# Cached attention: scores 512 columns wide, from eight slots of turned keys

### What does this kernel compute?

```python
def fox_sample(q, k, v, logf, k_past, v_past, lf_past):   # 8 sequences, 8 queries, 4 heads of 64, 2048 past keys
    suffix = (lax.cumsum(lf_past, axis=1, reverse=True) - lf_past).transpose(0, 2, 1)
    cn = jnp.cumsum(logf, axis=1).transpose(0, 2, 1)
    lp = jnp.einsum('bqhd,bkhd->bhqk', q, k_past) * scale + cn[..., :, None] + suffix[..., None, :]
    ln = jnp.einsum('bqhd,bkhd->bhqk', q, k) * scale + cn[..., :, None] - cn[..., None, :]
    ln = jnp.where(jnp.tril(jnp.ones((t, t), dtype=bool)), ln, -jnp.inf)
    p = jax.nn.softmax(jnp.concatenate([lp, ln], -1), -1)
    return (jnp.einsum('bhqk,bkhd->bqhd', p[..., :n_past], v_past)
            + jnp.einsum('bhqk,bkhd->bqhd', p[..., n_past:], v))
# k_past = gather_pages(cache_k[layer], page_table): 16 pages of 128 tokens for each sequence
```

### What was edited?

- Eight slots `kTs` in place of two: four where the second pair of score buffers was, four in the buffer of `x`. All eight steps of a sequence turn and copy keys, and only then are its scores made, as 512-column matmuls: the four column groups each take another slot, twice (pairs 0 and 1). The order of the score columns changes (`k_place`), and the bias terms follow it.
- The turned keys alternate between PSUM banks 0 and 1; bank 1 is also that of the scores.
- The scores of the new keys, before made for each sequence, are made once for all eight at the start and added to `newb`.
- The exponentials are written in place (`xs`), so no separate buffer `pp`.
- The later steps of each sequence (turning the maximum, its broadcast, the subtraction, the exponentials, the values) move one to three steps later, and the whole program has 75 steps in place of 73.
- Keys are gathered in quarters (32 to 64 issues in the two layers), each sent when the two steps on that quarter are done.
- `x` is read back after the last scores, behind the first half of `w_out`, and no longer at the start.
- The weights of mLSTM's chunks and `vm` are laid out anew so that the slots are free in time.

```diff
@@ -432,15 +430,22 @@
         w_out = [kbuf[:, :].rearrange("p (k n) -> p k n", k=KD), slab[0]]
         ln1 = ring[:, 2, 2 * D_MODEL:4 * D_MODEL]
 
-        wexp = carve(x_words, 0, HEADS, SEQ)
-        wexp_s = carve(x_words, HEADS * SEQ, HEADS, NS)
-        vm = carve(x_words, HEADS * (SEQ + NS), HEADS, DEC_BATCH * HD)
-
-        CACHE_STEPS = 8 * (DEC_BATCH + 1) + 1
+        wexp = carve(x_words, 0, NP, HEADS, P)
+        wexp_s = carve(x_words, NP * SLAB, HEADS, NS)
+        vm = [carve(x_words, at, DEC_BATCH * HD) for at in (0, SLAB, 2 * SLAB, NP * SLAB + GW)]
+
+        K_SLOTS = 8
+        kTs = [carve(r01, 2 * NK * HQ + i * SLAB, SLAB) for i in range(4)] + [carve(x_words, 5 * SLAB + GW + i * SLAB, SLAB) for i in range(4)]
+
+        def k_place(k):
+
+            return k % 4 * 4 + k // 4
+
+        CACHE_STEPS = 8 * (DEC_BATCH + 1) + 3
 
         MIX = [(kind, t) for t in range(NT) for kind in "bc"]
         M_STEPS, D_STEPS = (2, 1, 2), (1, 1)
-        MT, BC, NEW = 0, P, 420
+        MT, BC = 0, P
         UP, INTER, DECAY = HEADS * (HD + 1), 2 * P, 448
         rows = [P] * NP + [NS]
         tiles = range(NT)
...
@@ -749,6 +755,14 @@
             for at, pair, st in of_heads("mlstm_n_sample"):
                 sp.dma_start(st.rearrange("o b d -> d (o b)"), cs4[at, pair, :, HD:HD + 1].rearrange("p b o -> p (b o)"),
                              allow_slow_non_contiguous=True).then_inc(cs_out, 16)
+            w_out_l = d["w_out"][L].rearrange("o (k p) c -> p (o k) c", p=P)
+
+            def load_ln(to, name):
+                sp.dma_start(to, d[name][L, :].to_broadcast([P, D_MODEL])).then_inc(ln_par, 16)
+
+            sp.wait_ge(e_kps, upto(e_kps, 8 * DEC_BATCH))
+            sp.dma_start(w_out[0], w_out_l[:, :, 0:SLAB]).then_inc(wout_in, 16)
+            sp.wait_ge(e_row, upto(e_row, 2 * DEC_BATCH))
             for t in tiles:
                 if layer > 0:
                     row = kept[t * P:t * P + rows[t], :]
...
@@ -757,13 +771,6 @@
                 else:
                     row = d["x_sample"].rearrange("b s n -> (b s) n")
                 sp.dma_start(x[0:rows[t], t, :], row).then_inc(s_x1, 16)
-            w_out_l = d["w_out"][L].rearrange("o (k p) c -> p (o k) c", p=P)
-
-            def load_ln(to, name):
-                sp.dma_start(to, d[name][L, :].to_broadcast([P, D_MODEL])).then_inc(ln_par, 16)
-
-            sp.wait_ge(e_kps, upto(e_kps, 8 * DEC_BATCH))
-            sp.dma_start(w_out[0], w_out_l[:, :, 0:SLAB]).then_inc(wout_in, 16)
             sp.wait_ge(d_pT, upto(d_pT, NP * HEADS))
             load_ln(ln1[:, 0:D_MODEL], "ln1_g")
             load_ln(ln1[:, D_MODEL:], "ln1_b")
...
@@ -851,23 +858,23 @@
 
         def gpsimd_layer(pool, layer):
             L, upto = slice(layer, layer + 1), counted(layer)
-            ck = d["cache_k"].rearrange("l n (a b) h e -> (l n a) (b h e)", b=KPP // 2)
+            ck = d["cache_k"].rearrange("l n (a b) h e -> (l n a) (b h e)", b=KPP // 4)
             cv = d["cache_v"].rearrange("l n (a b) h e -> (l n a) (b h e)", b=KPP)
             cl = d["cache_logf"].rearrange("l n (a b) h -> (l n a) (b h)", b=KPP)
 
             def gather(to, table, b, sem):
                 pool.indirect_dma_start(to, None, table, bass.IndirectOffsetOnAxis(idx_u[:, b:b + 1], 0)).then_inc(sem, 16)
 
-            pool.wait_ge(idx_set, upto(idx_set, 2))
-
-            def gather_keys(b, half):
-                w = KPP * GW // 2
-                pool.indirect_dma_start(kbuf[:, half * w:(half + 1) * w], None, ck,
-                                        bass.IndirectOffsetOnAxis(idx_k[:, half, b:b + 1], 0)).then_inc(k_in[half], 16)
+            pool.wait_ge(idx_set, upto(idx_set, 4))
+
+            def gather_keys(b, part):
+                w = KPP * GW // 4
+                pool.indirect_dma_start(kbuf[:, part * w:(part + 1) * w], None, ck,
+                                        bass.IndirectOffsetOnAxis(idx_k[:, part, b:b + 1], 0)).then_inc(k_in[part], 16)
 
             pool.wait_ge(gate_sb, upto(gate_sb, 1))
-            for half in range(2):
-                gather_keys(0, half)
+            for part in range(4):
+                gather_keys(0, part)
             pool.wait_ge(z_ps, upto(z_ps, UNIT_NO[layer]["M5", len(SLAB_PAIRS[layer]) - 1, 1] + 1))
             pool.wait_ge(w_sums, upto(w_sums, SUMS[layer]))
             for b in range(DEC_BATCH):
...
@@ -967,7 +974,7 @@
 
             def copy_scores(j):
 
-                act.wait_ge(e_row, upto(e_row, 8 * j + 8))
+                act.wait_ge(e_row, upto(e_row, 2 * j + 2))
                 if j >= 2:
                     act.wait_ge(e_s, upto(e_s, j - 1))
                 f(srow[j % 2], ps[:, 1, :], ACT.Copy).then_inc(e_rsb, 1)
...
@@ -977,16 +984,14 @@
                 i, g = u // 8, u % 8
                 if i < DEC_BATCH:
                     act.wait_ge(e_kps, upto(e_kps, u + 1))
-                    if u >= 2:
-                        act.wait_ge(e_row, upto(e_row, u - 1))
-                    f(kTs[u % 2], ps[:, 0, :], ACT.Copy).then_inc(e_ksb, 1)
+                    if i > 0:
+                        act.wait_ge(e_row, upto(e_row, 2 * i - 1 + g % 2))
+                    f(kTs[g], ps[:, u % 2, :], ACT.Copy).then_inc(e_ksb, 1)
                 if g == 0 and 0 < i <= DEC_BATCH:
                     copy_scores(i - 1)
-                if g == 7 and i > 0:
-                    act.wait_ge(e_xs, upto(e_xs, i))
-                    if i > 2:
-                        act.wait_ge(e_pv, upto(e_pv, i - 2))
-                    f(pp[(i - 1) % 2], xs[(i - 1) % 2], ACT.Exp).then_inc(e_p, 1)
+                if g == 0 and i > 1:
+                    act.wait_ge(e_xs, upto(e_xs, i - 1))
+                    f(xs[i % 2], xs[i % 2], ACT.Exp).then_inc(e_p, 1)
 
             steps = iter(range(CACHE_STEPS))
 
...
@@ -1052,7 +1057,7 @@
                     if early:
                         memory_weights(t, 3)
                 else:
-                    cache_steps(4 if i == 2 * NT - 2 else 3)
+                    cache_steps(4)
                 if i == 2 * NP - 1:
                     act.wait_ge(mix_state, upto(mix_state, 2 * NP))
                     for par in range(2):
...
@@ -1522,30 +1525,30 @@
             def cache_step(u):
 
                 i, g = u // 8 - 1, u % 8
-                if g == 0 and i >= 1:
+                X = xs[i % 2]
+                if g == 1 and 0 <= i < DEC_BATCH:
+                    dve.wait_ge(e_s, upto(e_s, i + 1))
+                    if i >= 2:
+                        dve.wait_ge(e_pv, upto(e_pv, i - 1))
+                    V.memset(X[NS:P, KPP, :], NEG)
+                    S = ps[:, 2, :].rearrange("p (k h t) -> p (k h) t", h=HEADS, t=DEC_SEQ)
+                    tt(X[:, 0:KPP, :].rearrange("p k (h t) -> p (k h) t", t=DEC_SEQ), S, b3(sfx[:, i].rearrange("p k h -> p (k h)"), DEC_SEQ), ALU.add)
+                    link(V.tensor_copy(X[0:NS, KPP, :], newb[0:NS, i].rearrange("p h t -> p (h t)")))
+                    V.tensor_reduce(pmax, X.rearrange("p k c -> p c k"), AX.X, ALU.max).then_inc(e_pm, 1)
+                if g == 1 and 1 <= i <= DEC_BATCH:
                     dve.wait_ge(e_p, upto(e_p, i))
-                    V.tensor_reduce(ptot, pp[(i - 1) % 2].rearrange("p k c -> p c k"), AX.X, ALU.add).then_inc(e_lf, 1)
+                    if i >= 2:
+                        dve.wait_ge(e_pv, upto(e_pv, i - 1))
+                    V.tensor_reduce(ptot, xs[(i - 1) % 2].rearrange("p k c -> p c k"), AX.X, ALU.add).then_inc(e_lf, 1)
                 if i < 0 or i >= DEC_BATCH:
                     return
-                X = xs[i % 2]
-                if g == 1:
-                    dve.wait_ge(e_s, upto(e_s, i + 1))
-                    dve.wait_ge(e_psum, upto(e_psum, i + 1))
-                    if i >= 2:
-                        dve.wait_ge(e_p, upto(e_p, i - 1))
-                    S = ps[:, 2, :].rearrange("p (k h t) -> p (k h) t", h=HEADS, t=DEC_SEQ)
-                    tt(X[:, 0:KPP, :].rearrange("p k (h t) -> p (k h) t", t=DEC_SEQ), S, b3(sfx[:, i].rearrange("p k h -> p (k h)"), DEC_SEQ), ALU.add)
-                    c = NEW + i % 2 * HQ
-                    link(tt(X[0:NS, KPP, :], ps[0:NS, 3, c:c + HQ], newb[0:NS, i].rearrange("p h t -> p (h t)"), ALU.add))
-                    V.tensor_reduce(pmax, X.rearrange("p k c -> p c k"), AX.X, ALU.max).then_inc(e_pm, 1)
-                    if i > 0:
-                        finish_sequence(i - 1)
-
-                if g == 4:
+                if g == 3 and i > 0:
+                    finish_sequence(i - 1)
+                if g == 5:
                     dve.wait_ge(e_mt, upto(e_mt, i + 1))
                     link(V.tensor_reduce(pcol[0:HQ, 0:1], ps[0:HQ, 2, MT:MT + P], AX.X, ALU.max))
                     V.tensor_scalar(pdiag[0:HQ], T("ident", HQ)[:, 0:HQ], pcol[0:HQ, 0:1], None, ALU.mult).then_inc(e_dg, 1)
-                if g == 6:
+                if g == 7:
                     dve.wait_ge(e_bc, upto(e_bc, i + 1))
```

(95 more changed lines are left out.)

4 lines of the change are left out of this document (2 added, 2 removed).

### Where does the old version spend its time?

One profiled execution on the slowest core, in us unless ns is written; L12 is line 12 of the kernel. 1 busy time (PEld: TensorE's weight loads), 2 busy tenths in 40 slices (PEclk: granted clock), 3 DMA queues, 4 the chain that ended last, 5 costly groups with the idle time before them and its releaser, 6 DMA issues.

```text
span 1511.7 us, 19926 instructions
## 1 busy us (share of the span) xinstructions
PE 1363.7 (90%) x7656; PEld 766.2 (51%) x7656; DVE 700.2 (46%) x1397; ACT 315.0 (21%) x637; POOL 131.9 (9%) x118
## 2 busy tenths in 40 slices
PE   8999999989999689999599999998999987999980
PEld 6454446655654445554246554565655453555540
DVE  3686654556654521111435855455676443111117
ACT  2010024423311111111211010443332011111122
POOL 0000201100000060000200002011100005000002
PEclk9999989988689689999799999899897987999995
DMA  9308935677341469999803221567762234999975
GB/s 302 99 16 265 295 85 196 227 188 211 112 139 56 140 235 400 397 404 377 300 34 113 78 66 63 147 245 210 171 244 84 58 139 155 379 397 399 399 297 187
DMA packets 137678, 313.97 MB, mean 208 GB/s; under 512 B 51332, under 2 KB 83076, under 8 KB 116484
## 3 DMA queue, kind: packets, MB, share of 16 engines
q1 hardware_dynamic: 109616, 194.81, 37.4%
q0 software_dynamic: 12672, 86.51, 16.9%
q10 hardware_dynamic: 15316, 31.62, 5.9%
HBM read 265.56 MB, written 47.35 MB: 207 GB/s over the span
## 4 chain that ended last, share of the span: by engine, by line
PE 67%; issue 15%; DVE 8%; DMA 4%; ACT 3%; POOL 2%; ACTq 1%; SPq 0%; POOLq 0%; DVEq 0%
PE ps L2150 16%; PE ps L2521 7%; PE ps L2196 6%; PE ps L2589 4%; PE ps L2345 4%; PE ps L2133 2%; PE ps L2306 2%; DVE z L1228 2%; PE ps L2596 2%; PE ps L2327 2%; DMA ring<-in_w 2%; PE ps L2626 2%; ACT ring L913 1%; PE ps L2433 1%; PE ps L2032 1%
## 5 line engine op out<-in xcount | busy, mean ns | idle before, releaser
L1228 DVE TENSOR_TENSOR z<-z,ps 128x512 f32<-128x512 f32 (+1 forms) x118 | 68.3, 600 | 287.8 <-ACT z L913 212.4
L2150 PE MATMUL ps<-ring,x 128*128 128x512 f32 x400 | 178.6, 601 | 0.0
L913 ACT ACTIVATE ring<-ps 128x512 f32<-128x512 f32 (+2 forms) x186 | 95.8, 542 | 254.3 <-PE ps L2345 138.3
L913 ACT ACTIVATE z<-ps 128x512 f32<-128x512 f32 (+3 forms) x137 | 71.6, 535 | 346.7 <-PE ps L2589 130.2
L2589 PE MATMUL ps<-ring,z 128*128 128x512 f32 x304 | 140.1, 615 | 3.9 <-DMA ring<-in_w 2.3
L2150 PEld LDWEIGHTS ps<-ring,x 128*128 128x128 f32 x400 | 75.2, 192 | 90.4 <-issue 89.4
L2345 PE MATMUL ps<-tab,kbuf 128*128 128x128 f32 x512 | 87.9, 298 | 16.9 <-ACT ring L913 14.7
L2589 PEld LDWEIGHTS ps<-ring,z 128*128 128x128 f32 x304 | 58.0, 196 | 72.5 <-issue 71.6
L865 POOL DMA_INDIRECT kbuf<-in_cache_k,idx_k x32 | 33.8, 1055 | 541.5 <-DVE small L1470 331.1
L2345 PEld LDWEIGHTS ps<-tab,kbuf 128*128 128x128 f32 x512 | 60.1, 150 | 34.8 <-issue 18.1
L2196 PE MATMUL ps<-ring,xT 128*128 128x512 f32 (+1 forms) x192 | 72.7, 537 | 0.8 <-ACT xT L913 0.8
(11 more groups left out here) (287 smaller groups left out, 1896.8 us busy)
## 6 DMA issues: line engine op xcount, KB each, us to landing
ring<-in_w SPq DMA_DIRECT2D x114, 1024.0 KB, 10.9
ring<-in_w_in SPq DMA_DIRECT2D x16, 1024.0 KB, 6.2
expert_rows<-zero SPq DMA_DIRECT2D x1, 13056.0 KB, 54.3
expert_rows<-z ACTq DMA_DIRECT2D x19, 512.0 KB, 7.9
z<-expert_rows ACTq DMA_DIRECT2D x17, 512.0 KB, 11.0
ring<-in_w_in SPq DMA_DIRECT2D x4, 2048.0 KB, 14.3
z<-expert_rows ACTq DMA_DIRECT2D x19, 256.0 KB, 9.2
expert_rows<-z ACTq DMA_DIRECT2D x38, 128.0 KB, 6.2
```

The costliest lines, as they stand in the source:

```text
L913: return nc.scalar.activation(out, in_, fn, **kw)
L1228: return V.tensor_tensor(out, a, b, op)
L2150: m = mm(ps[:, bank, :], turned[:, k, :], part[:, k, :], start=(k == 0), stop=(k == QK - 1))
```

### What were the times without the change?

| | before |
|---|---|
| median of 3 runs | 1504.47 us |
| the profiled execution, own time | 1513.53 us |
| its span | 1511.7 us |
| TensorE busy | 1363.7 us (90%) |
| VectorE busy | 700.2 us (46%) |
| ScalarE busy | 315.0 us (21%) |
| DMA, mean over the span | 208 GB/s |
| chain that ended last: TensorE / issue / VectorE / DMA / ScalarE | 67% / 15% / 8% / 4% / 3% |

### What was predicted before the run?

TensorE was taken to set the pace where the change acts. The terms -27 - 5 - 7 + 10 + 3 gave -26 us on 1504.5 us, trimmed a little to 1482 us, range 1468 to 1500 us.

### Did it help?

The edit saved 1.1% of the run time.

The changed kernel takes 1487.37 us, the median of 4 runs (1480.64 to 1494.60), against 1503.60 us for the kernel before (1496.14 to 1505.22); the ratio is 0.989, with a 95% interval of 0.985 to 0.993. The profiled execution took 1491.98 us where that of before took 1513.53, and its span 1490.1 us where it was 1511.7. The traces thus differ by 21.6 us and the medians by 16.2, as the traced execution of before lies 9.9 us above its median and that of the changed kernel 4.6 above its own.

What follows compares the result with a forecast made beforehand.

Steps and rivals of the forecast that it cites:

- TensorE sets the pace, and work taken off it comes off the time.: Cached attention: TensorE busy 37.1 and 35.0 of 40 us, so its saved work comes off nearly whole; other engines' chains mostly hide.
- The scores are bound by an issue pace of 45 ns, so 512 columns cut them to 31 us, a saving of 27.: Score matmuls: 1024 instructions, 58.0 us busy, become 256 of 512 columns, taking about 31 us, 27 us saved.
- The new keys' scores save 5 us.: New keys' scores: making them once saves some 5 of 6.7 us.
- Two banks save 7 us of waiting for copies, and the boundary between sequences costs 10.: Key turning: two banks remove about half of 14.7 us of ScalarE-copy waits; waits at 16 sequence boundaries cost 10 us.
- Longer tail, smaller gathers and later load of x: 3 us.: Two more steps at the end, smaller key gathers and the later load of x together cost 3 us.

### Why was the prediction right, and where its steps were wrong?

1482 us were predicted, with 1468 to 1500 as the range; 1487.4 were measured, a ratio of 0.989 (0.985 to 0.993). The main cause of the gain: TensorE set the pace of the cached attention's stage, and making all scores of a sequence in one batch, with the new keys' scores made once, took work off it. In the stage its busy time fell from 382.0 to 343.9 us over both layers, 38.1 less. This is read from the traces of both kernels; no run undid the batch alone. The order of the key and value gathers gave back much of it: idle time rose by 17.3 us, and TensorE's wait for keys alone from 0.2 to 17.5 us. With nothing but the first key quarter moved ahead of the values, the kernel took 1464 to 1477 us in its comparable runs and the wait was 0.5 us.

- **"TensorE sets the pace, and work taken off it comes off the time."** Right, as long as keys are there. VectorE and ScalarE kept their busy times (125 and 81 us a layer), and the two stages shrank by 20.8 us, the 38.1 less the 17.3.
- **"The scores are bound by an issue pace of 45 ns, so 512 columns cut them to 31 us, a saving of 27."** The saving was real and its reason wrong. Eight narrow instructions alone took 0.36 us, but 64 in one batch take 1.93 us, 0.24 for eight. The 0.12 us more is what each short batch costs, and there were 128 of them: by this estimate some 15 us at the full clock. Batching removes that; the width does not. Narrow matmuls in the same batch, with stores of 4-byte elements left out of both kernels, made it 3.4 us slower (1491.9 against 1488.4, with intervals that overlap). In size, the scores went from 58.0 to 39.4 us: 18.6 of the 27, as six batches that follow a wait for keys ran at a lower granted clock (2.90 to 3.62 us in place of 1.90). With the gathers' order changed and the wait gone, they took 32.2 us, nearly the 31 forecast.
- **"The new keys' scores save 5 us."** Right: 6.7 to 2.2 us.
- **"Two banks save 7 us of waiting for copies, and the boundary between sequences costs 10."** The boundary was mis-sized. By the forecast the wait for copies would have gone from 14.7 to 17.7 us, and it fell to 5.3 with the boundary's share in it. New waits for VectorE came in its place, 8.0 us before the maximum's broadcast where there were 1.5.
- **"Longer tail, smaller gathers and later load of x: 3 us."** This step failed. No such price was put on the order of the gathers. The values step moved two steps later; GpSimd's program holds the next first quarter behind it and behind 2 MB of values; the quarter then lands 8.5 to 9.9 us after its issue, and TensorE waits. One landed after 18.1 us, behind four stores of 4-byte elements, and made 5.6 of the 17.5 us. The quarters themselves did not cost but save: with halves in the same order the wait was 40.5 us, 18.9 of it behind those stores, and the kernel took 1517.6 us. The later load of `x` showed no wait.
- **What was not in the sum.** Matmuls of the prompt attention that the change does not touch were busy some 10 us less (31.0 to 25.7 and 31.2 to 26.4 us), a quarter of the 38.1. This is not the clock of one execution of the changed kernel. All nine traces of kernels with the change have these groups at 25.3 to 26.7 us, but for one at 29.5, and one of them is of an execution of 1527.5 us with a lower mean clock (0.917) than the traced one of before (0.922). The kernel before was traced once, and no run shows what in the change does it. So the forecast came near partly by luck: its saved work came to 32 us where the traces have 38.1, and its waits to 6 us where they have 17.3.

Open: why runs of the changed kernel spread from 1480 to 1502 us. Stores of 4-byte elements that get ahead of the gather of the eighth sequence's keys explain part: they cost one layer of one traced run its gain. They got ahead where TensorE had stood still for 2.6 us without a wait that the profile shows. But the kernel without these stores still took 1488 us.

### What carries over to other kernels?

Where a step is moved later in one engine's program, follow the counter that it sends: another engine's in-order program, here GpSimd's, may hold unrelated work behind that wait. Price a group of small matmuls by a long batch and by a short one before putting its cost down to the instructions' size. An edit that shifts work by a microsecond or two can decide which of two DMA queues comes first, so compare traces before calling its cost the edit's own.

### What did the runs show of the hardware?

- Stores in 4-byte elements held gathers of another queue back. Key gathers issued behind four of them, 512 elements each, landed in 17.2 to 21.4 us in the seven stages traced with the changed kernel's order of gathers, and TensorE waited 4.4 to 10.6 us for them. First key quarters elsewhere in the chains of the changed kernel landed in 8.3 to 9.9 us. Without the eight stores of the two layers the profile has 4,224 packets fewer, and no wait at that gather. They are not the only thing that draws a gather out: two second quarters took 14.4 and 16.3 us without them. The Trainium skill, "DMA: Bandwidth & Descriptors", under "Queues, rings and completion order", says that each DMA engine takes turns between its queues packet by packet. By that rule the gather shares with the stores and does not wait for all of them; the traces show it landing about 10 us late. That without the stores the kernel with 128-column score matmuls gained 24 us (1515.7 to 1491.9) is measured; which part of the path is crowded, and whether packets took turns on it, no run here shows.
- Matmuls of 32 rows out on four column groups cost the same for each column at 128, 256 and 512 columns within a long batch at the full clock: 64 instructions of 128 columns took 1.93 us, 32 of 256 columns 1.73 us before and 1.86 us after, and 16 of 512 columns 1.90 us, all of them 8,192 columns in sum.
- A wait of a few microseconds had a price beyond itself: behind waits of 1.3 to 5.6 us, six of seven batches of 16 score matmuls took 2.9 to 3.6 us in place of 1.9. In the 4 us behind one of 2.4 us the granted clock was 0.63, between its two levels; behind one of 1.6 us the batch still took 1.90.
